# A hybrid attention, GLA and MoE step in two layers: one weight load, one ScalarE copy and one VectorE copy change places in the order

### What is the reference?

```python
def trunk_layer(x, cond, p, ...):
    mod = (jnp.matmul(jax.nn.silu(cond), p['w_ada']) + p['b_ada'])[:, None, :]
    sh1, sc1, g1, sh2, sc2, g2 = jnp.split(mod, 6, axis=-1)
    h = rmsnorm(x, p['norm1']) * (1 + sc1) + sh1
    q, k, v, gq, gk, gv, gg, lr_f, lr_b, ga, gb = _split_proj(jnp.matmul(h, p['w_in']))
    q = rmsnorm(q.reshape(b, t, KV_HEADS, GROUP, HEAD_DIM), p['q_norm'])
    k = rmsnorm(k.reshape(b, t, KV_HEADS, HEAD_DIM), p['k_norm'])
    ...                                              # rotation of q, k; attention
    la_f = jax.nn.log_sigmoid((jnp.matmul(lr_f, p['gla_w2'][0]) + p['gla_b'][0])) / GLA_GATE_NORM
    la_b = jax.nn.log_sigmoid((jnp.matmul(lr_b, p['gla_w2'][1]) + p['gla_b'][1])) / GLA_GATE_NORM
    ...                                              # GLA, merge, w_out, grouped MoE
```

### Which lines change?

Three things change places, and nothing is computed otherwise. In the list of loads, ada unit 5 (`VECTOR_ADA[1]`) of layer 0 stands behind projection unit 3 instead of unit 2. On ScalarE in layer 0, the copy of the row of ada unit 0 stands behind `inv_root` and the copy of `shift_row` instead of ahead of both. On VectorE in both layers, the copy of the low-rank rows to `lrt` stands behind norm and rotation of q and k instead of ahead of them.

```diff
@@ -188,7 +188,7 @@
         for n in range(len(IN_UNITS)):
             if (l, "in", n) not in HALVED:
                 out.append((l, "in", n))
-            if l == 0 and n == 2:
+            if l == 0 and n == 3:
                 out.append((l, "ada", VECTOR_ADA[1]))
@@ -1148,15 +1148,14 @@
                 if l:
                     act.wait_ge(x_done, l)
-                for a in FIRST_ADA[:1] if l == 0 else []:
-                    ada_copy(l, a)
                 inv_root(BIG_RMS, RSQ * l + 1)
+                if l == 0:
+                    act.wait_ge(g_nt, CS_ROWS)
+                    copy(shift_row, ps[0:KT * S, 5, 0:P]).then_inc(g_nt_copied, 1)
                 for a in early_units(l)[:1]:
                     ada_copy(l, a)
                 if l == 0:
-                    act.wait_ge(g_nt, CS_ROWS)
-                    copy(shift_row, ps[0:KT * S, 5, 0:P]).then_inc(g_nt_copied, 1)
-                    for a in FIRST_ADA[1:]:
+                    for a in FIRST_ADA:
                         ada_copy(l, a)
                 modulate(l)
@@ -1526,9 +1525,6 @@
                 inv_rms(QK_RMS, HD, sm[:, 32:52], RSQ * l + 2, lambda: ada_blocks(l, 4))
-                dve.wait_ge(proj_lr, l + 1)
-                link(dve.memset(lrt[32 * LR_COPIES:32 * LR_COPIES + 1, :], 1.0))
-                dve.tensor_copy(lrt[0:32 * LR_COPIES, :], ps[0:32 * LR_COPIES, 4, 0:NT]).then_inc(lr_copied, 1)
                 for s in range(S):
                     v = tm[:, s, 0:V0].rearrange("p (h d) -> p h d", d=HD)
@@ -1549,6 +1545,9 @@
                 link(ins)
                 dve.tensor_tensor(tm[:, 1, 0:V0], ereg[:, 0, 0:V0], ereg[:, 1, 0:V0], ALU.add).then_inc(qk_ready, 1)
 
+                dve.wait_ge(proj_lr, l + 1)
+                link(dve.memset(lrt[32 * LR_COPIES:32 * LR_COPIES + 1, :], 1.0))
+                dve.tensor_copy(lrt[0:32 * LR_COPIES, :], ps[0:32 * LR_COPIES, 4, 0:NT]).then_inc(lr_copied, 1)
                 for s in range(S):
                     dve.wait_ge(la_mm, 2 * l + s + 1)
```

### What does the profiler show before the change?

The page is one execution under the profiler, slowest core; times in us unless marked ns, Lnnn a source line. Parts: engine busy times, 40 slices in busy tenths (PEclk is TensorE's granted clock), DMA queues, the critical chain, the costliest instruction groups (busy, mean ns, idle before and its releaser), DMA issues.

```text
span 1021.2 us, 13614 instructions
## 1 busy us (share of the span) xinstructions
PE 957.3 (94%) x4882; PEld 562.9 (55%) x4882; DVE 383.1 (38%) x1010; ACT 237.9 (23%) x521; POOL 100.0 (10%) x85
## 2 busy tenths in 40 slices
PE   3999999999989999999899999899899899999987
PEld 1348876767845443443344687777686444344333
DVE  4098612783261222222351421258535222222124
ACT  2113222520123111111130312352101222111111
POOL 0000003741100000000000000066310000000000
PEclk9999999999999999999999999999899999999999
DMA  9899552256989998999998533240867999989992
GB/s 391 371 365 418 206 209 104 100 201 271 404 348 400 416 421 352 424 421 421 426 427 350 202 105 143 83 165 6 335 281 284 400 415 421 422 360 422 422 421 102
DMA packets 37378, 317.48 MB, mean 311 GB/s; under 512 B 4280, under 2 KB 4432, under 8 KB 5328
## 3 DMA queue, kind: packets, MB, share of 16 engines
q1 hardware_dynamic: 36144, 311.28, 74.5%
q0 software_dynamic: 1184, 5.53, 1.4%
HBM read 314.93 MB, written 1.86 MB: 310 GB/s over the span
## 4 chain that ended last, share of the span: by engine, by line
PE 77%; DMA 13%; DVE 5%; ACT 3%; issue 2%; SPq 0%; ACTq 0%; DVEq 0%
PE ps L1011 18%; DMA ring<-w_gu 12%; PE ps L562 11%; PE ps L1023 7%; PE ps L705 7%; PE ps L900 5%; PE ps L969 3%; PE ps L886 3%; PE ps L723 3%; PE ps L818 2%; PE ps L575 2%; PE ps L663 2%; PE ps L984 1%; PE ps L542 1%; PE ps L672 1%
## 5 line engine op out<-in xcount | busy, mean ns | idle before, releaser
L1011 PE MATMUL ps<-ring,tmq 128*64 128x512 f32 x928 | 214.1, 602 | 18.6 <-DMA ring<-w_gu 15.0
L1011 PEld LDWEIGHTS ps<-ring,tmq 128*64 128x64 f32 x928 | 68.3, 138 | 145.0 <-issue 127.8
L562 PE MATMUL ps<-more,ring 128*128 128x256 f32 x512 | 114.3, 381 | 0.5 <-ACT more L1080 0.5
L1023 PE MATMUL ps<-ring,tmq 128*64 128x512 f32 x512 | 113.8, 596 | 0.0
L562 PEld LDWEIGHTS ps<-more,ring 128*128 128x128 f32 x512 | 96.1, 190 | 15.5 <-issue 2.6
L1843 DVE TENSOR_TENSOR tmq<-tmq,ps 128x256 f32<-128x256 f32 x32 | 13.5, 422 | 208.1 <-ACT tmq L1335 208.1
L1080 ACT ACTIVATE tmq<-ps 128x256 f32<-128x256 f32 (+3 forms) x124 | 55.7, 462 | 149.0 <-PE ps L705 62.8
L1023 PEld LDWEIGHTS ps<-ring,tmq 128*64 128x64 f32 x512 | 35.1, 137 | 65.8 <-issue 62.1
L705 PE MATMUL ps<-ring,more 128*128 128x512 f32 (+1 forms) x192 | 69.9, 523 | 0.0
L1854 DVE SCALAR_TENSOR_TENSOR x<-ps,mod,x 128x128 f32<-128x128 f32 x256 | 67.6, 342 | 1.9 <-PE ps L969 1.9
L1335 ACT ACTIVATE tmq<-ps 128x256 f32<-128x256 f32 x32 | 12.3, 384 | 228.1 <-PE ps L1011 228.1
(11 more groups left out here) (251 smaller groups left out, 1022.5 us busy)
## 6 DMA issues: line engine op xcount, KB each, us to landing
ring<-w_gu SPq DMA_DIRECT2D x116, 1024.0 KB, 14.1
ring<-w_down SPq DMA_DIRECT2D x64, 1024.0 KB, 12.4
ring<-w_ada SPq DMA_DIRECT2D x24, 2048.0 KB, 11.5
ring<-w_in SPq DMA_DIRECT2D x14, 2048.0 KB, 17.4
ring<-w_out SPq DMA_DIRECT2D x4, 2048.0 KB, 10.9
more<-w_gu SPq DMA_DIRECT2D x8, 1024.0 KB, 14.5
cst<-consts SPq DMA_DIRECT2D x2, 2080.0 KB, 16.0
ring<-w_in SPq DMA_DIRECT2D x4, 1024.0 KB, 23.7
```

What stands on the lines that cost most here:

```text
L562: mm = pe.matmul(ps[:, 5, i * NT:(i + 1) * NT], w[:, k, m * P:(m + 1) * P], h[:, k, :], start=k == 0, stop=k == KT - 1)
L1011: mm = pe.matmul(ps[r:r + SLOTS, half, :].rearrange("p (j n) -> p j n", j=2), hg[:, k, e, 0:SLOTS], gu_unit(l, kh, e, in_more)[:, part, :, ...
L1023: mm = pe.matmul(ps[r:r + SLOTS, 2 + n, :], at_[:, k, r:r + SLOTS], down_unit(l, k // 2)[:, e, k % 2, n * 512:(n + 1) * 512], start=k == 0 ...
```

### How fast was the old version?

| | before |
|---|---|
| median of 3 runs | 1023.12 us (1019.81 to 1024.83) |
| the profiled execution | 1023.12 us, its span 1021.2 us |
| mean granted TensorE clock | 0.989 |
| TensorE busy | 957.3 us (94%) |
| VectorE busy | 383.1 us (38%) |
| ScalarE busy | 237.9 us (23%) |
| first projection matmul (L663) starts | 23.18 us |
| load of ada unit 5 issued | 52.70 us |
| loads of projection units 3 and 4 issued | 59.56 us |
| issue to landing, projection unit 3 (1152 KB) | 5.2 us |
| DMA rate from 65 to 70 us | 431 GB/s |

### What was predicted before the run?

Up to 130 us TensorE runs almost without a pause, so what holds it there moves the end. Delays of 0.9 + 2.9 = 3.8 us, against a possible clock gain, led to 1026.3 us, between 1021.3 and 1029.8.

### Faster or slower?

The kernel now needs 0.85% more time.

| | before | after |
|---|---|---|
| median | 1022.57 us (11 runs, 1017.98 to 1024.83) | 1030.70 us (11 runs, 1025.77 to 1033.16) |
| ratio | | 1.0085, 95% interval 1.0064 to 1.0104 |
| the profiled execution, its span | 1023.12 us, 1021.2 us | 1027.79 us, 1025.6 us |
| idle of TensorE ahead of the decay matmul (L715), layer 0 | none | 3.9 us |
| first gate chunk (L562) starts in the chain | 97.32 us | 104.40 us |

The account below looks back on a forecast made before the run.

Parts of the forecast that it names:

- 0.9 us for the ScalarE copy: Layer 0 start: unit 0's row copied at about 17.95 instead of 15.85 us, so the modulation may start about 0.9 us later.
- a stall of 2.9 us ahead of the decay matmul: Layer 0: low-rank rows copied at 85.5 us, against TensorE there at 82.6, a new stall of 2.9 us.
- the term for the clock behind it: Behind the stall ahead of the decay matmul, layer 0: the prediction listed no time for a lower clock.
- the landing of the load: Vector unit 5's 2048 KB load, issued at 59.56 us, needs about 7.4 us and lands near 67.9, first delay included.
- 17.6 in the sum: VectorE, layer 0: products 10.1 us to 78.1, root's last steps at 78.8, then 6.05 + 0.7 to the copy's end, 85.5.
- In layer 1 nothing changes: Layer 1, low-rank copy behind norm and rotation: VectorE has no such products there, so no change in time.
- The one chance in four that the clock stays up for the whole start: Start: later unit 2 fills part of the stretch with little work; some 2.8 us come back, one chance in four.

### Why was the prediction wrong?

The prediction was 1026.3 us, no more than 1029.8, from two terms: 0.9 us for the ScalarE copy and a stall of 2.9 us ahead of the decay matmul. The kernel took 1030.70 us, 0.85% or about 8.7 us more than the kernel before. The stall came where it was forecast and for the reason given. What failed is its size, and the term for the clock behind it, which was put at nothing.

- **Main cause: the late load and the late copy meet.** With the load of ada unit 5 behind projection unit 3, VectorE gets its eight products with these columns 5.6 us later (69.11 instead of 63.54 us). With the low-rank copy behind norm and rotation, another 6.9 us lie between the last step of the root of q and k, which follows those products, and the rows that TensorE needs. TensorE stood 3.9 us ahead of the decay matmul (L715). With the load moved alone the ratio was 0.9997, with the copy moved alone 1.0028, with both together 1.0087, which is the loss of the whole change (1.0085).
- **The stall was sized at 2.9 us; it was 3.9.** The step at fault is the landing of the load. I took 7.4 us from issue to landing, scaled from a smaller load by the rate of a busy stretch; it took 8.22 us (8.08 us in the run without the ScalarE part). From the first product to the finished copy it took 17.75 us, against 17.6 in the sum.
- **The lower clock behind the stall was left out: 2.0 us.** The decay matmuls took 2.90 instead of 1.72 us and the 64 matmuls behind them 14.59 instead of 13.81, at a granted clock of 0.50 from 88 to 91 us. With TensorE kept busy through the same wait both were back at 1.72 and 13.82 us at 1.00. I had read the 0.50 at the first projection in the trace of before, as something that the change might take away, and did not ask whether the stall that I forecast would bring a second such stretch. The mean granted clock was 0.97 from 85 to 88 us, 0.50 to 91 us and 0.96 to 94 us; from these means I estimate that the clock fell 0.9 us after the work had resumed at 86.91 us. The Trainium skill, "TensorE: Matmul & The Clock Gate", Part 1, says that a hardware monitor sets this clock by how busy the engine has been recently, and that the effective clock is either 1.2 or 2.4 GHz; the trace agrees, as the fall follows the stall and the 0.50 is the lower of these two levels.
- **"About 0.9 us" for the ScalarE copy met the size, in part by luck.** It was forecast as the delay of the modulation, which the first projection waits for. That projection started 1.6 us later in the mean: at 24.44 to 25.64 us in the four traces with this part, at 23.18 to 23.86 in the four without. Some 0.7 us came back because its 16 matmuls took 8.69 instead of 9.42 us in the mean, as the low clock fell on fewer of them, and this leaves 0.9 us. At projection chunk 4 (the first at L705) it is 60.12 us with this part (59.34 to 60.80) against 59.21 without (58.63 to 59.65). These ranges overlap, the copy moved alone measured 1.0009 (0.9987 to 1.0031), and the two other edits without it lost as much as all three, so no run shows the 0.9 us by itself. The Trainium skill, "TensorE: Matmul & The Clock Gate", Part 1, says that the number of matmuls that run at the lower clock when a kernel starts varies between runs of one kernel; the traces agree for the first projection: the four kernels without this part do the same work up to 51 us, and this first projection took 8.75, 8.80, 10.04 and 10.09 us in them. The one chance in four that the clock stays up for the whole start was not seen in any trace.
- **"In layer 1 nothing changes" was wrong by 0.35 us.** I took VectorE to be free earlier there, having no products. But it waits for ScalarE's root of q and k, which stands behind the copy of the projection chunk in both layers, so norm and rotation end just as TensorE arrives: from the end of projection chunk 5 to the 64 matmuls at L723 it is 10.59 or 10.60 us in the five traces with the low-rank copy moved, and 10.24 or 10.25 in the three without.

The sum of what the traces show: 0.9 + 3.9 + 1.96 + 0.35 = 7.1 us, within the 6.5 to 10.6 us of the interval. The 1.6 us up to its middle stay open. They do not lie close behind the stall, as from the first gate chunk (L562) on TensorE took the same 125.98 or 125.99 us to a point near 223 us in all eight traces. One profile can't settle them further on: from the first gate chunk to the end the eight traces took between 918.8 and 925.4 us. The granted clock points at a part: its mean was 0.9884 over 28 executions of the changed kernel and 0.9914 over 38 of the kernel before. As time at 0.50 takes twice as long, this is 3.1 us over the span by my estimate, of which the 2.0 us behind the stall are in the sum already; the other 1.1 us are not clear of chance. That spread is also why the profiled execution, whose span is 4.4 us above that of before, shows less than the medians: 7.1 us at the first gate chunk, of which 2.7 were regained by the end.

A check of the main cause from the other side: with the first 16 matmuls of the next projection put ahead of the decay matmul, the changed kernel waited 0.48 instead of 3.9 us, kept its clock, and the ratio fell from 1.0085 to 1.0046. It stayed above the 1.002 that I expected of it.

### What carries over to other kernels?

When two moves delay the same engine, add them up at the point where the critical engine next waits for it: here the copied rows were ready 5.9 us early, the late load took 3.9 us of that and the new place of the copy 6.1, and only together did they overdraw it by more than a trifle. Behind every forecast stall of TensorE write a second term for its clock; here 3.9 us of standing cost 2.0 us more, in one trace with the whole change and in one without its ScalarE part. If a stall can't be avoided, look for work of the same engine that does not depend on the late operand: 3.6 us of matmuls moved ahead of it took away most of both.

### What did the runs show of the hardware?

- Two stalls of TensorE, of 3.89 and 3.75 us in two kernels, were each followed by matmuls at a granted clock of 0.50, which cost 1.96 us both times. A wait of 0.48 us had no such cost (granted clock 1.00).
- The same work up to 51 us, in four kernels, had its first 16 projection matmuls in 8.75, 8.80, 10.04 and 10.09 us, by where the clock of 0.50 began and ended.
- A 128x128 by 128x256 product in float32 is two matmul rows of about 0.216 us each: 16 products made 32 rows and took 6.91 us.
- A 2048 KB load that met an almost idle queue took 8.22 us to land. In its first 2 us the transfers moved 131 GB/s, where they moved 387 and 426 GB/s in the 6 us that followed. By these rates some 2.9 MB moved before it had landed, more than the load itself, so other transfers, such as the loads issued from 61.17 us on, moved beside it; which of the two made it slow is not shown:

```profile
60.80:62.80 2.00, 2.00 (x6) 0.81 (x5) 1.31 (x1) 0.60 (x1) 0.00 (x0) 1.00 0.68 131
62.80:65.00 2.20, 2.20 (x7) 1.00 (x6) 1.84 (x3) 0.00 (x0) 0.00 (x0) 1.00 0.93 387
65.00:69.10 4.10, 4.10 (x11) 1.79 (x10) 0.00 (x0) 0.60 (x1) 0.00 (x0) 1.00 1.00 426
```
